# Order of the last slot products, the first-half additions and the next layer's first weight remainder at the end of the experts' stage

**Profiler page.** The page is one execution under the profiler, slowest core; times in us unless marked ns, Lnnn a source line. Parts: engine busy times, 40 slices in busy tenths (PEclk is TensorE's granted clock), DMA queues, the critical chain, the costliest instruction groups (busy, mean ns, idle before and its releaser), DMA issues.

```text
span 1933.4 us, 28685 instructions
## 1 busy us (share of the span) xinstructions
PE 1831.7 (95%) x10231; PEld 1163.7 (60%) x10231; DVE 863.5 (45%) x1647; ACT 763.6 (39%) x1394; POOL 77.5 (4%) x98
## 2 busy tenths in 40 slices
PE   8999999998999999999999999999999999999997
PEld 6779998875799988874333333335975333333334
DVE  5766556579765566961111111114883111111113
ACT  5554334547543345523332333334532333332333
POOL 3300000120000000000000000000010000000000
PEclk9999999998999999999999999999998999999999
DMA  9545654551355545169999999998338999999995
GB/s 322 203 142 196 196 182 162 169 174 34 119 196 190 181 145 183 43 241 421 393 422 422 422 422 422 421 422 312 131 131 353 397 419 422 422 422 421 423 421 240
DMA packets 154621, 549.12 MB, mean 284 GB/s; under 512 B 10702, under 2 KB 70440, under 8 KB 106152
## 3 DMA queue, kind: packets, MB, share of 16 engines
q1 hardware_dynamic: 151128, 539.52, 71.8%
q0 software_dynamic: 3088, 8.10, 1.3%
q10 hardware_dynamic: 320, 0.34, 0.1%
HBM read 546.81 MB, written 1.11 MB: 283 GB/s over the span
## 4 chain that ended last, share of the span: by engine, by line
PE 60%; DMA 29%; DVE 6%; ACT 2%; issue 1%; POOL 1%; SPq 0%; POOLq 0%; DVEq 0%; ACTq 0%
DMA raw<-in_w_expert_down 28%; PE pb L1228 27%; PE pb L1787 8%; PE pb L1757 8%; PE pb L1523 6%; PE pb L1766 1%; PE pb L1357 1%; PE pb L1457 1%; PE pb L1776 1%; PE pb L1334 1%; PE pb L1723 1%; PE pb L1380 1%; POOL rms L781 1%; DVE parts L1939 1%; PE pb L1240 1%
## 5 line engine op out<-in xcount | busy, mean ns | idle before, releaser
L1757 PE MATMUL pb<-raw,xw 128*64 128x512 f32 x1824 | 440.3, 607 | 1.0
L1939 DVE TENSOR_TENSOR parts<-raw,parts 128x2048 fp32r<-128x2048 f32 (+1 forms) x138 | 307.3, 2232 | 112.0 <-ACT parts L801 109.0
L801 ACT ACTIVATE parts<-raw 128x2048 fp32r<-128x2048 f32 (+1 forms) x138 | 256.5, 1867 | 209.3 <-PE pb L1228 152.8
L1228 PE MATMUL pb<-xT,parts 128*128 128x256 f32 (+1 forms) x2712 | 333.3, 283 | 0.0
L1228 PEld LDWEIGHTS pb<-xT,parts 128*128 128x128 f32 (+1 forms) x2712 | 329.2, 191 | 4.7 <-issue 2.9
L2534 DVE TENSOR_TENSOR qk<-qk,pb 128x256 f32<-128x256 f32 x126 | 53.1, 421 | 612.0 <-ACT qk L1087 611.9
L1228 PE MATMUL pb<-parts,xT 128*128 128x512 f32 (+1 forms) x1200 | 273.0, 386 | 3.0 <-DVE xT L1950 2.2
L1787 PE MATMUL pb<-raw,qk 128*64 128x512 f32 x912 | 217.6, 601 | 46.1 <-DMA raw<-in_w_expert_down 46.1
L1228 PEld LDWEIGHTS pb<-parts,xT 128*128 128x128 f32 x1200 | 218.7, 190 | 49.1 <-issue 3.7
L1757 PEld LDWEIGHTS pb<-raw,xw 128*64 128x64 f32 x1824 | 112.6, 136 | 201.5 <-issue 150.2
L1787 PEld LDWEIGHTS pb<-raw,qk 128*64 128x64 f32 x912 | 61.1, 136 | 196.3 <-issue 138.9
(11 more groups left out here) (320 smaller groups left out, 1465.6 us busy)
## 6 DMA issues: line engine op xcount, KB each, us to landing
raw<-in_w_expert_gate SPq DMA_DIRECT2D x114, 1024.0 KB, 12.7
raw<-in_w_expert_up SPq DMA_DIRECT2D x114, 1024.0 KB, 12.4
raw<-in_w_expert_down SPq DMA_DIRECT2D x114, 1024.0 KB, 12.7
raw<-in_w_ffn_gate SPq DMA_DIRECT2D x22, 1024.0 KB, 5.1
raw<-in_w_ffn_up SPq DMA_DIRECT2D x22, 1024.0 KB, 5.1
raw<-in_w_ffn_down SPq DMA_DIRECT2D x22, 1024.0 KB, 5.1
raw<-in_w_in SPq DMA_DIRECT2D x16, 1024.0 KB, 5.1
spare<-in_w_expert_gate SPq DMA_DIRECT2D x12, 1024.0 KB, 10.2
```

The lines of the kernel that those rows point to most:

```text
L801: nc.scalar.activation(parts[:, (SPL0[seg] + k) % SPL, 0, 0:kk * nn], raw[:, place, 0:kk * nn], ACT.Copy).then_inc(hi_done[seg], 1)
L1228: ins = mm(out_ap, b if flip else a, a if flip else b, start=first and n == 0, stop=last and n == 2)
L1757: ins = mm(pb[m][rows, :], xw[:, 4 * hf + k, :], w[:, k, :], start=(hf == 0 and k < 2), stop=(hf == 1 and k >= 2))
L1939: v.tensor_tensor(two[:, 1, :], raw[:, place, 0:kk * nn], two[:, 0, :].bitcast(F32), ALU.subtract)\
```

**Old kernel.**

| what | before |
|---|---|
| median of 3 runs | 1937.32 us (1935.61 to 1939.54) |
| the profiled execution's own time, its span | 1935.18 us, 1933.4 us |
| PE busy, DVE busy, ACT busy | 1831.7, 863.5, 763.6 us |
| mean granted clock of TensorE | 0.989 |
| layer 0, last group of slots: ACT first parts | starts 1333.54, 1.27 us for two |
| layer 0, last group of slots: DVE remainders | starts 1334.26, 1.41 us for two |
| layer 0, ACT first part of the next weight (L801) | starts 1334.70, 1.92 us |
| layer 1, last group of slots: DVE remainders | starts 1919.28, 1.41 us for two |

**Task.**

```python
for l in range(DEPTH):                      # DEPTH = 2
    x = x + hybrid_mixer(rmsnorm(x, norm_mix[l]), w_in[l], ...)     # begins with h @ w_in
    x = x + hierarchical_moe(rmsnorm(x, norm_ffn[l]), ...)
return rmsnorm(x, norm_final)

def hierarchical_moe(h, ...):
    ...
    y_slots = lax.map(expert_block, (x_slots, block_expert)).reshape(cap, d)
    y_assign = y_slots[dest] * g_sorted[:, None].astype(h.dtype)
    y = jax.ops.segment_sum(y_assign, tok_sorted, num_segments=t)
    return y.reshape(b, s, d)
```

**Modification.** On TensorE the products that complete the first column half (`into_tokens(0, t, 3)`) come after six, instead of twelve, products of the second half; in layer 0 the four products that complete the second half (`into_tokens(1, t, 3)`, two products each) come behind the turning of the first half. On VectorE the two additions of the first half come ahead of the remainder of the next layer's first weight tile (layer 0 only). Nothing is added or left out.

```diff
                 slots_turned(3)
                 for sc in range(3):
-                    for t in range(NT):
-                        into_tokens(1, t, sc)
-                for half in range(2):
-                    for t in range(NT):
-                        into_tokens(half, t, 3)
+                    into_tokens(1, 0, sc)
+                for t in range(NT):
+                    into_tokens(0, t, 3)
+                for sc in range(3):
+                    into_tokens(1, 1, sc)
                 if l == 0:
                     turn_half(8, 0)
+                into_tokens(1, 0, 3)
+                into_tokens(1, 1, 3)
...
                 low_slots(3)
-                if l == 0:
-                    split_to(2, 1)
 
                 def add(c, t):
                     dve.wait_ge(op_ready2, 4 * l + 2 * c + t + 1)
...
                 add(0, 0)
                 add(0, 1)
+                if l == 0:
+                    split_to(2, 1)
```

**Forecast.** The prediction took a chain of waits between TensorE and VectorE at layer 0's end to set the time. Gains of 2.4 (order), 1.0 (clock) and 0.35 us (layer 1's end) sum to 3.75 us: 1933.6 us, range 1931.6 to 1936.4.

**After the run.** About level: a run takes 0.32% less time than it did.

The changed kernel took 1931.46 us (median of 7 runs, 1927.36 to 1932.56) against 1937.32 us (median of 7 runs, 1932.84 to 1939.54) before. The ratio is 0.9968, 95% interval 0.9958 to 0.9977, so 0.32% faster, by 5.9 us in the medians. The same kernel timed again beside new runs of before took 1932.58 against 1937.17 us, ratio 0.9975 (0.9965 to 0.9984).

The account below looks back on a forecast made before the run.

Parts of the forecast that it names:

- The order: Layer 0's end: the turning starts 2.8 us earlier, the first projection products at 1341.05 instead of 1343.47, 2.4 us gained.
- The clock: Layer 0's 12 projection products: 60% that TensorE's clock stays up, worth up to 1.6 us, 1.0 us in the mean.
- the weight remainder would now hold the remainders of xT: Layer 0's end, VectorE: running 1337.0 to 1339.3, it holds the xT remainders about 0.4 us; those end at 1341.0.
- Behind layer 0's end: After layer 0's end: TensorE works nearly without a gap and releases the next experts' loads, so the gain should be kept.
- The end of the last layer: End of layer 1: with two additions done earlier, the third starts near 1923.1 instead of 1923.4, 0.35 us gained.
- The way to a slower kernel: Later weight remainder delays the next load; clock at 0.50 through 24 projection products costs 3.5 us, ending near 1938.1; slower 4%.

**Why the prediction was right in its direction and too small in its size.**

The forecast was 1933.6 us with a range from 1931.6 to 1936.4 us; measured were 1931.46 us. The main cause of the gain is at layer 0's end: the way from the last group's first product to the product behind the second turning became 3.8 to 5.1 us shorter, 2.5 us by the new order and 1.3 to 2.6 us because TensorE's clock no longer fell there. The order was forecast rightly, the clock was mis-sized, and what the clock did further on was put at nothing.

**The order: right.** The forecast was that the projection would start 2.4 us earlier, because the first-half bank is complete sooner, VectorE adds before it takes the 2.28 us weight remainder, and the turning no longer waits. The traces show 2.52 us: 7.26 instead of 9.78 us from the group's first product to the projection, the same in the three traces with this order at layer 0's end (two of the full change, one with the end of layer 1 as before). Neither part does it alone. With only VectorE's additions moved the distance was 8.58 us; with only TensorE's products moved it was 9.77 us, since the turning waited 2.57 us for additions that still stood behind the remainder. The forecast that the weight remainder would now hold the remainders of xT was also right: they start when it ends. One reading was off and cost little: a product was taken at 0.22 us "by the 4.79 us for 20", which is 0.24 us; the 16 products took 3.94 us, and the turning began 2.72 instead of 2.8 us earlier.

**The clock: the step that failed.** The term for the clock was 1.0 us: 60% that it would stay up, times up to 1.6 us (12 products in 4.34 us against 2.7 us, again at 0.22 us each). The granted clock was 1.00 at this place in all three traces with the full order there, and the clock was worth 1.3 us against one execution of the kernel before and 2.6 us against the other. What a fall costs was read from the only execution in sight, in which it lasted 3.5 us and cost 1.3 us (12 projection products in 4.34 instead of 3.04 us). A second execution of the same kernel before, with the same idle stretches of 1.70 and 2.19 us, had 6.9 us at the low level: 12 products in 5.49 us, and 16.05 instead of 14.75 us up to the product behind the second turning. Against the 10.91 to 10.93 us of the changed kernel, layer 0's end is 3.8 us shorter by one execution of before and 5.1 us by the other, of which 1.3 and 2.6 us are the clock. That this share is the clock and not the order was shown by the kernel before with useless multiplications in its two idle stretches: same order, projection at the same place (9.76 us), clock at 1.00, 12 products in 3.00 us, and 0.13% (0.04 to 0.22%) faster. The Trainium skill, "TensorE: Matmul & The Clock Gate", Part 1, says of the slow multiplications at a kernel's start that the gate's timing does not restart with the kernel and that the same kernel therefore shows different counts of them from run to run. The two traces of the kernel before show the like for a fall in mid-kernel: 4.34 and 5.49 us for the same 12.

**Behind layer 0's end: put at nothing.** The forecast was that what follows would keep the gain. It did up to layer 1's router: from the second turning to there it is 90.94 to 90.98 us in all eight traces. From the router's gather products to the first down product of the experts, though, the two traces before took 29.42 and 28.57 us and the two of the change 26.57 and 26.56 us, with a shorter low clock, so 2.0 to 2.9 us more were gained there, for which the forecast has no term.

**The end of the last layer: right in its mechanism, small.** Forecast 0.35 us, measured 0.18 us from the last group's first product to the issue of the last store (10.44 instead of 10.62 us), and 0.17 us against a kernel with only this order put back. In layer 1 the last addition waits behind a multiplication by the gain of 1.23 us in either order, so only the start of the third addition, 0.2 us earlier, passes on.

**The sum.** From the first product of layer 0's last group to the end of the span the kernel before took 599.7 and 600.6 us in its two traces, the changed one 593.8 and 593.2 us: 5.9 to 7.4 us less. Of this 3.8 to 5.1 us are layer 0's end, 0.2 us the end of the last layer, and 2.0 to 2.9 us the router; between the router and the last group one trace of the change lost 1.0 us again (434.83 against 433.84 us), the other nothing. The runs gave 0.32% (0.23 to 0.42%), 6.2 us; in a second set 0.25% (0.16 to 0.35%), 4.8 us; and 0.19% (0.10 to 0.28%), 3.7 us, with layer 0's part alone. A gain of 4.5 to 5.4 us lies in all three intervals.

**What stays open** is whether the router's share is owed to the change. Its way was long (28.57 to 29.42 us) in both traces of the kernel before and in the one with layer 0 changed and layer 1 not, and short (26.56 to 26.80 us) in both of the change and in those with VectorE's part alone, TensorE's part alone, and filled gaps. So it does not go with the order at layer 0's end. Nor do the other runs settle it: the mean granted clock was 0.9877 over 64 runs of the kernel before and 0.9894 over 17 of the changed one, an estimated 6 us less at the low level in 1937 us, where the fall at layer 0's end is 3.5 to 6.9 us; but it was 0.9890 over the 11 runs with VectorE's part alone, whose trace still has that fall.

**The way to a slower kernel** that was named, a later weight remainder and a clock at 0.50 through 24 products, did not come: the load behind the weight remainder was issued 0.4 us later in the course (5.66 instead of 5.27 us after the group's first product), and TensorE still ran from the second turning through the 84 products behind it without a wait.

**What to carry to other kernels.**

When an engine's list puts a long instruction that nobody waits for yet (here 2.3 us of weight remainder) before a short one that the other engine waits for, exchange them, and have the other engine complete that input first; here either move alone gave 1.2 us or nothing of the distance, both together 2.5 us. Then look for independent products to put into the wait that is left: with four of them behind the turning TensorE's clock stayed up in the one trace in which the waits stayed as long as before. And take the cost of a fall of the clock from more than one execution, since the same gaps cost 1.3 us in one and 2.6 us in another. Compare two traces not only at the place of the change but by distances up to the end: here 2.0 to 2.9 us of the difference lay 100 us further on.

**What the runs showed of the hardware.**

- The clock fell after two idle stretches of 1.70 and 2.19 us with eight turnings (1.09 us) between them, and did not fall after 2.57 and 1.26 us with the turnings and four products (together about 2.0 us) between them. The total idle time, 3.89 and 3.83 us, was nearly the same, so the sum of the idle time alone does not tell the two apart. The first was seen in two executions, the second in one; that what stood between decided is likely, not shown.
- With equal instructions and equal waits, the low clock lasted 3.5 us in one execution and 6.9 us in the other.
- The low clock in layer 1's router was not the same in all executions either: the way from its gather products to the first down product took 29.42 us in one trace of the kernel before and 28.57 us in the other, and 29.37 us against 26.57 us in two traces with the same order at layer 0's end.
- Useless multiplications in idle stretches made the kernel faster, ratio 0.9987 (0.9978 to 0.9996).
